# The 24 modulation batches all on TensorE, in 32-column tiles at four column positions

### What does this kernel compute?

```python
c_act = jax.nn.silu(c)
mod = (c_act @ w_mod[l] + b_mod[l])[:, None, :]
sh1, sc1, g1, sh2, sc2, g2 = jnp.split(mod, 6, axis=-1)
h = rmsnorm(x, norm1_w[l]) * (1.0 + sc1) + sh1
x = x + g1 * mixer(h, ...)
h = rmsnorm(x, norm2_w[l]) * (1.0 + sc2) + sh2
x = x + g2 * swiglu(h, w_ffn_in[l], w_ffn_out[l])
```

### What was edited?

Batches 8 to 23 move from DVE to PE (mod_piece); ACT copies their sums out of PSUM. The stationary tile shrinks from 64 to 32 columns, and the four k-tiles of a piece go to the column positions 0, 32, 64 and 96, in the head as well. The tile cz moves to an address that the SSM groups overwrite, so DVE writes it anew (spread) after each half of them, and PE waits for that before sp0 and sp1. The pieces in sp0 come a little closer together, and the summing is a chunk later.

```diff
-        cz = sb("cz", [P, 16, 64], W + 69632)
+        cz = sb("cz", [P, 16, 32], W + 102400)
...
-        for n0, c0, k, per in ((8, 4, 24, 1.25), (14, C0["sp0"] + 4, 12, 1), (17, C0["sp1"] + 4, 8, 1),
+        for n0, c0, k, per in ((8, 4, 24, 1.25), (14, C0["sp0"] + 4, 12, 0.9), (17, C0["sp1"] + 4, 8, 1),
...
-        MSUM = {c + 1: n for n, c in MLAST.items()}
-        MDONE = {c + 2: n for n, c in MLAST.items()}
+        MROW = {c + 1: n for n, c in MLAST.items()}
+        MSUM = {c + 2: n for n, c in MLAST.items()}
+        MDONE = {c + 3: n for n, c in MLAST.items()}
...
                 for j in range(4):
                     pe.wait_ge(mod_in[j], 16 * n + 16)
                     for k in range(4):
-                        mm = pe.matmul(pw[64 * (k % 2):64 * (k % 2) + 64, n % 2, :], cz[:, 4 * j + k, :], mod_slot(4 * n + j)[:, k, :],
-                                       start=j == 0 and k < 2, stop=j == 3 and k >= 2)
+                        mm = pe.matmul(pw[32 * k:32 * k + 32, n % 2, :], cz[:, 4 * j + k, :], mod_slot(4 * n + j)[:, k, :],
+                                       start=j == 0, stop=j == 3)
                     mm.then_inc(mod_used, 1)
+
+            def mod_piece(m):
+
+                n, j = m // 4, m % 4
+                pe.wait_ge(mod_in[j], 16 * n + 16)
+                if j == 0:
+                    pe.wait_ge(macc_ok, n)
+                for k in range(4):
+                    mm = pe.matmul(pw[32 * k:32 * k + 32, 4, :], cz[:, 4 * j + k, :], mod_slot(m)[:, k, :], start=j == 0, stop=j == 3)
+                mm.then_inc(mod_used, 1)
+
+            def ride(c):
+
+                for m in MDVE.get(c - 1, ()):
+                    mod_piece(m)
+                if c in MSUM:
+                    mod_block(MSUM[c])
...
+                pe.wait_ge(cz_ok, 2 + h)
                 eight(f"sp{h}", ys, late(ys, 12, grp, 4 * h + 5))
...
+            def ride(c):
+
+                if c in MROW:
+                    n = MROW[c]
+                    act.wait_ge(mod_used, 4 * n + 4)
+                    act.activation(MACC[n % 2][:, :], pw[:, 4, :], ACT.Copy).then_inc(macc_ok, 1)
...
-            def mod_piece(m):
-
-                n, j = m // 4, m % 4
-                acc = MACC[n % 2]
-                src = mod_slot(m)
-                dve.wait_ge(mod_in[j], 16 * n + 16)
-                for k in range(4):
-                    a = 4 * j + k
-                    if a == 0:
-                        ins = dve.tensor_scalar(acc[:, :], src[:, 0, :], cact[:, 0:1], None, ALU.mult)
-                    else:
-                        ins = dve.scalar_tensor_tensor(acc[:, :], src[:, k, :], cact[:, a:a + 1], acc[:, :], ALU.mult, ALU.add)
-                    if k < 3:
-                        dve.drain()
-                ins.then_inc(mod_used, 1)
...
-                for m in MDVE.get(c, ()):
-                    mod_piece(m)
...
+            def spread():
+
+                dve.memset(cz[:, :, :], 0.0)
+                dve.drain()
+                dve.tensor_copy(cz[:, :, 0:1], cact[:, :].rearrange("p (k a) -> p k a", a=1)).then_inc(cz_ok, 1)
+
+            spread()
...
                     group(i, h, 1)
 
+                spread()
+
```

More of the change, by code:

```diff
@@ L481, in _ @@
                 chunk(c, c, acts)
-                if c in MSUM:
-                    mod_block(MSUM[c])
+                ride(c)
             pe.wait_ge(oneh_in, 16)
@@ L612, in eight @@
                     chunk(C0[ph] + j, E0[ph] + j, first if first and j == 0 else rhs)
-                    if C0[ph] + j in MSUM:
-                        mod_block(MSUM[C0[ph] + j])
+                    ride(C0[ph] + j)
             def late(rhs, k0, sm, n):
@@ L1430, in _ @@
             dve.memset(ones[:, :], 1.0).then_inc(ones_ok, 1)
-            dve.memset(cz[:, :, :], 0.0)
-            dve.drain()
             for s_, n in ((post, 4), (cb_ev, 1), (xt_ev, 2), (y_ev, 1), (grp, 1)):
@@ L1437, in _ @@
             dve.wait_ge(cact_ok, 1)
-            dve.tensor_copy(cz[:, :, 0:1], cact[:, :].rearrange("p (k a) -> p k a", a=1)).then_inc(cz_ok, 1)
+            def spread():
[3 more added lines that the diff above has]
+            spread()
             def modulate(m, src, gain, norm, sh, sc):
```

### Where does the old version spend its time?

One profiled execution on the slowest core, in us unless ns is written; L12 is line 12 of the kernel. 1 busy time (PEld: TensorE's weight loads), 2 busy tenths in 40 slices (PEclk: granted clock), 3 DMA queues, 4 the chain that ended last, 5 costly groups with the idle time before them and its releaser, 6 DMA issues.

```text
span 3543.3 us, 61349 instructions
## 1 busy us (share of the span) xinstructions
PE 3338.4 (94%) x26763; PEld 3234.2 (91%) x26763; DVE 2196.4 (62%) x2603; ACT 1475.5 (42%) x1542; POOL 29.1 (1%) x12
## 2 busy tenths in 40 slices
PE   7999999999999999799999999689998899999999
PEld 3799988989988999799999999689997899999999
DVE  1676567777777767776544455674585546855655
ACT  1334554544444443333333333354444544454343
POOL 0000000000000000100000000200000000000000
PEclk9999999999999999899999999899998899999999
DMA  8786544456444656476555555344444254434544
GB/s 356 312 319 241 193 163 167 166 226 256 163 165 171 252 208 246 182 274 239 189 179 184 176 185 181 126 149 156 177 168 158 73 188 180 165 131 170 182 167 155
DMA packets 100512, 685.20 MB, mean 193 GB/s; under 512 B 10928, under 2 KB 14064, under 8 KB 24981
## 3 DMA queue, kind: packets, MB, share of 16 engines
q1 hardware_dynamic: 93024, 655.04, 50.9%
q10 hardware_dynamic: 7220, 26.25, 2.0%
HBM read 674.86 MB, written 9.53 MB: 193 GB/s over the span
## 4 chain that ended last, share of the span: by engine, by line
PE 76%; DVE 13%; ACT 3%; DMA 3%; DVEq 2%; issue 2%; POOL 1%; ACTq 0%; POOLq 0%; SPq 0%
PE accp L421 22%; PE accp L422 21%; PE accp L423 21%; DVE wlo L1338 3%; DVE cv L1558 2%; PE accp L699 1%; DMA mraw_a<-wm 1%; PE accp L701 1%; PE accp L700 1%; DVEq L1557 1%; PE pw L445 1%; DVE hrec L1358 1%; DVE dec L1576 1%; PE pw L815 1%; PE pw L607 1%
## 5 line engine op out<-in xcount | busy, mean ns | idle before, releaser
L421 PE MATMUL accp<-act_hi,whi 128*128 128x256 f32 x6048 | 1741.5, 288 | 53.8 <-POOL act_lo L399 44.5
L422 PE MATMUL accp<-act_lo,whi 128*128 128x256 f32 x6048 | 1720.9, 285 | 0.0
L423 PE MATMUL accp<-act_hi,wlo 128*128 128x256 f32 x6048 | 1720.5, 284 | 0.0
L1338 DVE TENSOR_TENSOR wlo<-raw,whi 128x2048 fp32r<-128x2048 f32 (+1 forms) x544 | 1203.4, 2215 | 615.0 <-ACT whi L907 611.7
L421 PEld LDWEIGHTS accp<-act_hi,whi 128*128 128x128 f32 x6048 | 1170.8, 194 | 64.8 <-issue 43.6
L422 PEld LDWEIGHTS accp<-act_lo,whi 128*128 128x128 f32 x6048 | 1171.0, 194 | 5.8 <-issue 5.3
L423 PEld LDWEIGHTS accp<-act_hi,wlo 128*128 128x128 f32 x6048 | 1170.2, 193 | 0.0
L907 ACT ACTIVATE whi<-raw 128x2048 fp32r<-128x2048 f32 (+1 forms) x544 | 1003.1, 1844 | 174.2 <-DMA raw<-w 126.6
L421 PE MATMUL accp<-hid_hi,whi 128*128 128x256 f32 x704 | 200.4, 285 | 6.7 <-DVE wlo L1338 5.3
L422 PE MATMUL accp<-hid_lo,whi 128*128 128x256 f32 x704 | 200.1, 284 | 0.0
L423 PE MATMUL accp<-hid_hi,wlo 128*128 128x256 f32 x704 | 200.0, 284 | 0.0
(11 more groups left out here) (418 smaller groups left out, 3603.7 us busy)
## 6 DMA issues: line engine op xcount, KB each, us to landing
raw<-w SPq DMA_DIRECT2D x480, 1024.0 KB, 4.8
mraw_a<-wm SPq DMA_DIRECT2D x56, 1024.0 KB, 7.7
raw<-w SPq DMA_DIRECT2D x64, 704.0 KB, 4.0
mraw_b<-wm SPq DMA_DIRECT2D x24, 1024.0 KB, 7.4
mraw_c<-wm SPq DMA_DIRECT2D x16, 1024.0 KB, 7.0
acb<-ac_d ACTq DMA_DIRECT2D x8, 1024.0 KB, 4.7
bw_d<-br_d ACTq DMA_DIRECT2D x4, 768.0 KB
xT<-xt SPq DMA_DIRECT2D x1, 2048.0 KB, 16.3
```

The costliest lines, as they stand in the source:

```text
L421: pe.matmul(acc, wh, xh, start=first, stop=False)
L422: pe.matmul(acc, wh, xl, start=False, stop=False)
L423: mm = pe.matmul(acc, wl, xh, start=False, stop=last)
L1338: dve.tensor_tensor(wlo[:, c % 4, 0:k, :], raw[:, c % 4, 0:k, :], whi[:, c % 4, 0:k, :].bitcast(F32), ALU.subtract).then_inc(lo_done, 1)
```

### What were the times without the change?

| | before |
|---|---|
| time, median of 3 runs (lowest to highest) | 3537.54 us (3536.18 to 3537.80) |
| the profiled execution's own time | 3545.13 us |
| its span | 3543.3 us |
| mean granted PE clock | 0.97 |
| busy: PE, PEld | 3338.4 us (94%), 3234.2 us (91%) |
| busy: DVE, ACT | 2196.4 us (62%), 1475.5 us (42%) |
| share of the chain that ended last: PE, DVE, ACT, DMA | 76%, 13%, 3%, 3% |
| head, first 111 us: PE busy, clock, DMA | 84.57 us, 0.90, 366 GB/s |
| DVE multiply-add on 128 x 512 (L1384), each | 750 ns |
| DVE memset of cz, 128 x 1024 (L1431) | 0.91 us |

### Did it help?

The kernel now needs 2.3% more time.

The kernel became slower: 3620.85 us (median of 4 runs, 3620.00 to 3622.35) against 3537.67 us for the kernel before in the same comparison. The ratio is 1.0233, with a 95% interval of 1.0219 to 1.0247: 83.2 us more.

What follows compares the result with a forecast made beforehand. The prediction took PE to set the time where the pieces ride, so added PE work adds to the end. 3537.5 + 64 (pieces) + 10 (wait) - 9 (head) = 3602.5 us; it predicted 3602 us, range 3585 to 3630 us.

Steps and rivals of the forecast that it cites:

- three terms: Riding pieces +64 us, new wait before sp0 and sp1 +10 us, head -9 us.
- DVE's relief is worth nothing: Where the pieces ride: taking some 190 us of multiply-adds off DVE gives PE nothing back.
- four positions overlap: Riding pieces: four matmuls on four column positions overlap, as two seemed to, so a piece costs 0.86 us.
- The price of a piece: Chunk stream: 0.86 us for four matmuls, about 1.0 us with entry into the stream.
- the term +64 us: Stages with riding pieces: 64 pieces at about 1.0 us each add 64 us.
- The new wait: Before sp0 and sp1: about 4.3 us of matmuls and 0.7 us of DVE, twice, +10 us.
- The gain in the head: Head: last batch, 9.96 us at low clock, takes about half, batch 1 likewise; loads pace between; -9 us.

### Why was the prediction right, and where its terms were off?

The forecast was 3602 us, with a range of 3585 to 3630 us; 3620.85 us was measured. The direction and the mechanism of the loss held. Two of its three terms were too kind, the pieces by 8 to 10 us and the head by 5 to 9 us.

**Main cause.** PE sets the time in every stage where the pieces ride (busy for 214.07 of 214.07 us in the qkv stage), and the change puts 64 pieces of four matmuls into its stream. The five stretches that hold them grew by 74.0 us together, of 83.2 us in all. Doing every piece twice in the changed kernel added another 54.3 us, so the time does follow what PE is given.

**That DVE's relief is worth nothing: right.** The forecast gave the 190 us taken off DVE no value, as PE had no gap. With DVE's chains cut to a quarter in the kernel before and nothing put on PE, DVE's busy time fell by 142 us and the kernel took 3536.61 us, ratio 0.9995 [0.9986, 1.0005]. The matmul-bound stage did not notice.

**That four positions overlap: right.** The forecast had seen two 64-column positions take 0.43 us per matmul, and expected four 32-column positions to take 0.86 us for the four. With three of the four matmuls left out of every riding piece, the gap between two chunks stayed at 1.19 us (1.20 us with four), and the kernel took 3626.14 us, against 3620.85 us with the whole change. The Trainium skill (TensorEngine Tiling (Array Packing), Theoretical Speedup) puts four 32-column tiles at up to 4 times the rate; this pair of runs agrees.

**The price of a piece, forecast at 1.0 us, was 1.16 us: the term +64 us measured +74 us.** The 0.86 us of streaming held: a second set of four cost 0.85 us. What was too small was the share for leaving the chunk's stream and coming back, taken as 0.14 us without a row behind it and measured as about 0.3 us (1.16 - 0.85). In the chunk each weight load hides behind the matmul before it; at a piece, the eight loads of its weights start 0.20 us after the last matmul of the chunk, the next chunk's first load starts only with its matmul, and the second matmul follows 0.22 us after the first and not 0.12 us. The Trainium skill (TensorEngine Tiling (Array Packing), Key Properties) says that a change of the tiling mode drains the engine; the trace agrees in so far as the loads stop running ahead at each change. Another group shows what the change of shape alone costs: the four products that sum a batch stand between two chunks as well, and when they read 32 rows in place of 128 the gap grew from 0.93 to 1.19 us, with loads that took no longer (181 to 187 ns each, against 192 ns). These 0.26 us are most of the 0.3 us. No run here had a piece of the chunk's own shape, so the rest stays open.

**The new wait, forecast at +10 us, cost 11 us.** PE waited for the rewritten stationary tile ahead of the first chunk of sp0 and of sp1, though the first piece rides behind the fourth chunk of either. It lost the 36 matmuls that had run while DVE finished the last group: idle for 9.28 us in place of 4.13 us. With the wait moved behind that chunk the kernel took 3609.53 us, 11.3 us less.

**The gain in the head, forecast at 9 us, is the step that failed.** It took PE's time on the last batch (9.96 us) and on the second batch, ahead of the sum of squares, as time of PE alone and halved both. But the loads were close behind in each: in the kernel before, the last pieces of the two batches had landed at 104.64 and 29.50 us, and PE was through at 107.28 and 32.11 us, 2.6 us later both times. Only that much was PE's to shorten, and it became 1.64 and 1.1 us. Nor was the last batch at the low clock throughout: the mean over its 9.96 us was 0.71. A gain that the forecast did not count lies in the third batch: its first buffer comes free, and the waiting load starts, 1.9 to 2.0 us after PE begins with it and not 3.7 us, and the remaining loads follow at their own pace of about 2.5 us for a piece.

Part of the gain went to the clock. PE's busy time in the first 111 us fell from 84.57 to 68.20 us and the mean granted clock from 0.90 to 0.75. The two products with ones behind the last batch took 1.81 and 1.85 us in place of 1.00 and 1.04 us, and in three of five traces with four positions the first chunk started 8.15 us after the last batch, where it was 6.5 us with two. With the head's part of the change alone the kernel took 3537.05 us, ratio 0.9998 [0.9989, 1.0007]: a gain of at most 4 us and perhaps none. The profiled executions of the two kernels start their first chunk 4.5 us apart, but over the five traces with four positions the start varies by 3 us for one and the same head (109.29 to 112.18 us), mostly with the time at which PE begins the third batch (41.75 to 43.99 us). The means, 110.5 us with four positions and 112.9 us with two, are 2.4 us apart. This term and the price of a piece were off the same way, so nothing cancelled: the sum was 18 us too low, within its range.

**The sum again, by what was measured:** 72 to 74 us for the pieces, 11 us for the wait and 0 to -4 us for the head make 79 to 85 us; 83.2 us were measured.

### What carries over to other kernels?

Moving work off an engine that waits for another onto the one that sets the time costs what the work costs there, however well it is packed: read from the stage's window which engine is busy without a gap before moving anything to it. Column tiles shorten what PE has to do anyway, but that is worth time only where PE and not a load ends the wait: in the head it brought at most 4 us. A small group of tiled matmuls dropped into a full-width stream pays for its entry and exit, here about 0.3 us on 0.85 us, so several pieces in a row are cheaper than one at a time: two in a row took 2.06 us between chunks, one took 1.21 us. Before halving PE's time on a group of matmuls that waits for no load, look when the last of its loads landed. Put a new wait in front of the instruction that needs it, not in front of the stage: that alone was 11 us of the 83.

### What did the runs show of the hardware that was not expected?

- Column positions cost nothing beyond the first: 1.19 us between chunks with one 512-column matmul, 1.20 us with four.
- A change of the tile's shape has a price of its own: four products between two chunks took 0.93 us with 128 rows and 1.19 us with 32 rows, and in the second case the weight loads ran ahead neither into the group nor out of it.
- A faster head lowered PE's granted clock. Over the first 111 us the mean was 0.71 to 0.77 in the five traces with four positions, and 0.90 and 0.94 in the two with two, at the same 366 GB/s of loads. PE's busy time there was 68 to 72 us and 83 to 85 us. Pieces then ran at the lower of the two levels (1.2 GHz, 1.93 us for eight records) or at the higher one (2.4 GHz, 1.07 us). For the pieces it mattered little, as both are below the 2.5 us of a load; the products behind the last batch, which wait for no load, took 0.8 us longer each in the changed kernel.
